# A transformer block's last MLP chunk: its first half also by seven block products, and the last outputs accumulated on product banks

## The chip, the cores and the metric

The kernel runs on one core of a Trainium2 chip. TensorE multiplies matrices out of the on-chip memory SBUF into eight banks of PSUM, VectorE and ScalarE work on both memories, GpSimd on SBUF alone, and each of them, like SyncE, can issue DMA transfers. Every engine works off its own queue in order; they meet only at semaphores. The metric is the device time of one execution in microseconds, the median of several runs.

## The reference

One decoder block on x of shape (1, 256, 1024) in float32: a gated pair of attention mixers, then an MLP with a squared ReLU, then a last normalization. The change touches only the MLP's end and what follows it:

```python
    h2 = rmsnorm(x, g_mlp[l])
    u = jax.nn.relu(jnp.einsum('bsd,df->bsf', h2, w_ff1[l]))
    x = x + jnp.einsum('bsf,fd->bsd', u * u, w_ff2[l])
return rmsnorm(x, g_final)
```

`w_ff1` is 1024 x 4096 and `w_ff2` 4096 x 1024.

## The kernel before

**Precision.** Every float32 operand is split into a high part (rounded to the format that TensorE multiplies fast, copied by ScalarE) and a low part (the rest, subtracted by VectorE). `product` issues three matmuls: high by high, high by low, low by high. So each weight tile passes from `raw` to `whi` (ScalarE) and `wlo` (VectorE) before TensorE can use it.

**MLP.** The hidden width of 4096 is cut into eight chunks of 512 (number 0 to 7; `FAST` is 7), each into two halves p of 256. For a half, `mlp_in` makes the 256 hidden columns, transposed, in bank `U_BANK` (48 matmuls of 256 columns; an "entry unit" below); ScalarE takes ReLU and square (`relu_square`) into `rows`. The way out is a product of a 256 x 256 left side (two blocks of rows by two of hidden columns: A11, A12, A21, A22) and a 256 x 1024 piece of `w_ff2` (B11 to B22, 512 columns wide). In chunks 1 to 6 it is made by seven block products instead of eight (Winograd's form of Strassen's scheme): VectorE forms sums of the left blocks (`left_sums`: S1 to S4), and sums of the weight blocks T1 to T4 are formed by accumulating DMAs on GpSimd's queue (`sum_blocks`: T1 and T3) and by VectorE (`block_sums`: T2 and T4). The seven products P1 to P7 accumulate in seven PSUM banks over all chunks and halves, so that the four output blocks are put together once at the end (`combine_banks`, `combine_rows`): c11 = x + P1 + P2, and with V = P6 - P1 and Q = V - P5: c12 = x + Q - P3, c21 = x + P4 + P7 - V, c22 = x + Q - P7. (In this kernel's signs; `p1_copy`, `v_sum` and `q_sum` hold P1, V and Q.)

**The last chunk.** Both halves of chunk 7 go out in the plain way, eight products each (`mlp_out_last`), into the four banks `ROW_BANK`. TensorE's order is: entry unit (7, 0), the seven products of (6, 1), entry unit (7, 1), then the plain products of both halves. While the entry unit (7, 1) runs, VectorE and ScalarE empty the seven product banks into `xs`.

**The end.** VectorE adds each finished output block to `xs` (`residual`), for c22 in the other direction (two quarters of 256 columns are put into PSUM ahead of the last matmuls, semaphore `pre_added`). ScalarE squares and sums the rows (`res_squares`, `squares`), GpSimd takes the power -1/2, and ScalarE and VectorE scale the rows (`final_act`, `gain`), which are stored. ScalarE's queue at the end reads:

```python
            res_squares(0, fin_res, SSQ_FIN)
            res_squares(1, fin_res, SSQ_FIN)
            final_act(0, 0)
            act.wait_ge(ff_done, 4)
            squares(ps[:, ROW_BANK[3], 0:QUART], QUART, SSQ_FIN + 3, prob[:, 3, 0:QUART])
            act.wait_ge(ff_done, 5)
            squares(tail_bank, QUART, SSQ_FIN + 4, prob[:, 3, QUART:HALF])
```

`final_act(0, 0)` needs the statistic of the first row tile, which VectorE sums (L1424) once the squares of residuals 0 and 1 are in. `u_low` (L1311) makes the low part of the last activations.

Of the kernel before, what the change touches and what calls it, by code (L numbers as in the profile page):

```python
# [103 lines left out]
PRODUCTS = ((P1, A11, B11), (P4, A22, T4), (P7, S3, T3), (P5, S1, T1), (P2, A12, B21), (P6, S2, T2), (P3, S4, B22))  # L104
FAST = FF_CHUNKS - 1
# [13 lines left out]
def hybrid_block(nc, x, g_mix, w_in, b_gate, g_cq, w_q_up, g_ckv, w_kv_up, w_o_a, w_o_b, w_out,  # L119
# [10 lines left out]
    with ExitStack() as ctx:  # L130
# [63 lines left out]
        tail_bank = ps[:, U_BANK, P:P + QUART]  # L194
# [106 lines left out]
        last_part = sem("last_part")  # L301
# [80 lines left out]
        def _(sp):  # L382
# [69 lines left out]
            load_w2(FAST, 1)  # L452
# [14 lines left out]
        def _(pool):  # L467
# [78 lines left out]
            pool.tensor_scalar(g_fin_row, g_fin_row, ROOT_D, None, ALU.mult).then_inc(gfin_ready, 1)  # L546
            pool.wait_ge(gfin_ready, 1)
# [16 lines left out]
        def _(act):  # L564
# [292 lines left out]
            def high_last(p):  # L857

                s, w = ff_landed(FAST, 2 + p), SLOT_W // 2
                act.wait_ge(w2_used, FAST * 2 + p - 1)  # L860
# [15 lines left out]
            def u_high(p):  # L876
                act.wait_ge(u_sq, FAST * 2 + p + 1)
                act.wait_ge(w2_used, FAST * 2 + p - 1)
                copy(left_hi_of[p][:, HALF:], left_raw[p][:, HALF:]).then_inc(uT_hi_done, 1)

            def mlp_chunk(c, first=False, last=False):
# [12 lines left out]
                if last:  # L894
                    high_last(0)
                    relu_square(c + 1, 0)
                else:
                    high_blocks(c + 1, 0)
                    high_t24(c + 1, 0)
                    relu_square(c + 1, 0)  # L900
                    high_t3(c + 1, 0)
# [53 lines left out]
        def _(dve):  # L955
# [249 lines left out]
            def residual(i, done, ready):  # L1205
# [3 lines left out]
                nc.vector.tensor_tensor(xr, ps[:, ROW_BANK[i], :], xr, ALU.add).then_inc(ready, 1)  # L1209
# [74 lines left out]
            def low_last(p):  # L1284
                s, w = (U_FF + 2 + p) % SLOTS, SLOT_W // 2
                for h in range(2):
                    dve.wait_ge(last_hi, 2 * p + h + 1)
                    nc.vector.tensor_tensor(wlo[:, s, h * w:(h + 1) * w], raw[:, s, h * w:(h + 1) * w],
                                            whi[:, s, h * w:(h + 1) * w].bitcast(F32),
                                            ALU.subtract).then_inc(last_lo, 1)  # L1290

            def left_sums(c, p):
# [9 lines left out]
                nc.vector.tensor_tensor(r[:, S4, :], r[:, S2, :], r[:, A12, :], ALU.subtract).then_inc(s_part, 1)  # L1302
# [21 lines left out]
            def combine_banks():  # L1324

                c11, c12, c21, c22 = (xs[:, t, n * HALF:(n + 1) * HALF] for t in range(TT) for n in range(2))
                dve.wait_ge(w2_used, 2 * FAST)
                dve.wait_ge(rows0_read, 4)
                nc.vector.tensor_tensor(c11, ps[:, P2, :], c11, ALU.add).then_inc(bank_read, 1)
                dve.wait_ge(p1_read, 1)  # L1330
                nc.vector.tensor_tensor(v_sum, ps[:, P6, :], p1_copy, ALU.subtract).then_inc(bank_read, 1)
                dve.wait_ge(bank_read, 2)
                nc.vector.scalar_tensor_tensor(out=q_sum, in0=ps[:, P5, :], scalar=-1.0, in1=v_sum, op0=ALU.mult,
                                               op1=ALU.add).then_inc(bank_read, 1)
                nc.vector.scalar_tensor_tensor(out=c12, in0=ps[:, P3, :], scalar=-1.0, in1=c12, op0=ALU.mult,
                                               op1=ALU.add).then_inc(bank_read, 1)
# [6 lines left out]
            def combine_rows():  # L1343
# [612 lines left out]
```

## Time and profile before

| what | value |
|---|---|
| median of 3 runs | 360.95 us (360.7 to 361.22) |
| the profiled execution | 361.16 us, its span 359.4 us |
| TensorE busy | 353.2 us, 98% of the span |
| VectorE busy | 286.0 us, 80% |
| ScalarE busy | 229.2 us, 64% |
| granted TensorE clock, mean | 0.999 of full |

The span is the part of the execution in which the engines' instructions lie; the rest is ahead of and behind it. Busy shares are means over stages: at the end of the program other engines decide than in its middle. A matmul's row gives the time from its start to a modelled end, and the rows of neighbours overlap, so the distance from start to start is its price.

### The profile page before, as it was taken

The numbers are of one execution on the slowest core, as the hardware profiler recorded it, in microseconds if no ns is written. First come the engines' busy times: TensorE is split into PE (matmuls) and PEld (weight loads), VectorE is DVE, ScalarE is ACT, GpSimd is POOL, SyncE is SP. The second block draws the span as 40 slices with busy tenths as digits, with TensorE's granted clock in tenths as the row PEclk, the third lists the DMA queues.
The fourth block names the chain that finished last, engine by engine and source line by source line (L and its number), as shares of the span: only waits on it lengthen the run. The fifth ranks groups of instructions, "written<-read, shape, count | busy, mean of one in ns | idle before, by whom it ended". The sixth has DMA issues, their size and how long they took to land.

```text
span 359.4 us, 5546 instructions
## 1 busy us (share of the span) xinstructions
PE 353.2 (98%) x2119; PEld 311.3 (87%) x2119; DVE 286.0 (80%) x402; ACT 229.2 (64%) x371; POOL 39.7 (11%) x61
## 2 busy tenths in 40 slices
PE   8999999999999999999999999999999999999994
PEld 8998889988888888888888999999999999999983
DVE  3878971789968747496687879999998898998585
ACT  4996445899675743182566567777668777665424
POOL 1242000000001000000022021111110111310001
PEclk9999999999999999999999999999999999999999
DMA  7998667491637245148076999999999999953003
GB/s 259 378 392 281 266 183 236 153 350 74 235 111 229 83 163 176 60 156 310 3 233 171 321 299 231 266 297 307 293 274 263 259 259 267 319 154 117 2 0 117
DMA packets 42197, 76.77 MB, mean 214 GB/s; under 512 B 1923, under 2 KB 19344, under 8 KB 41920
## 3 DMA queue, kind: packets, MB, share of 16 engines
q1 hardware_dynamic: 37840, 66.59, 53.8%
q0 software_dynamic: 4176, 9.64, 13.5%
q8 instruction: 13, 0.21, 0.2%
q10 hardware_dynamic: 160, 0.27, 0.2%
q14 instruction: 8, 0.07, 0.1%
HBM read 75.44 MB, written 1.05 MB: 213 GB/s over the span
## 4 chain that ended last, share of the span: by engine, by line
PE 98%; POOLq 0%; DVE 0%; issue 0%; DVEq 0%; ACT 0%; POOL 0%
PE ps L1455 30%; PE ps L1456 29%; PE ps L1457 29%; PE ps L1462 4%; PE ps L1677 2%; PE ps L1704 2%; PE ps L1562 1%; PE ps L1571 1%; PE ps L1600 0%; PE ps L1595 0%; PE ps L1605 0%; POOLq L130 0%; DVE qkT_b L1446 0%; DVEq L130 0%; ACT prob L586 0%
## 5 line engine op out<-in xcount | busy, mean ns | idle before, releaser
L566 ACT ACTIVATE whi<-raw 128x1024 fp32r<-128x1024 f32 (+3 forms) x127 | 118.8, 989 | 18.0 <-PE ps L1457 17.4
L964 DVE TENSOR_TENSOR wlo<-raw,whi 128x1024 fp32r<-128x1024 f32 (+1 forms) x56 | 64.0, 1186 | 14.9 <-ACT whi L566 14.9
L1455 PE MATMUL ps<-whi,xT_hi 128*128 128x512 f32 (+2 forms) x188 | 72.6, 386 | 0.0
L1457 PE MATMUL ps<-whi,xT_lo 128*128 128x512 f32 (+2 forms) x188 | 71.2, 379 | 0.0
L1456 PE MATMUL ps<-wlo,xT_hi 128*128 128x512 f32 (+2 forms) x188 | 71.1, 378 | 0.0
L1457 PE MATMUL ps<-xT_hi,wlo 128*128 128x256 f32 x224 | 63.4, 283 | 0.0
L1456 PE MATMUL ps<-xT_lo,whi 128*128 128x256 f32 x224 | 63.4, 283 | 0.0
L1455 PE MATMUL ps<-xT_hi,whi 128*128 128x256 f32 x224 | 63.3, 283 | 0.0
L1455 PE MATMUL ps<-whi,lat_hi 128*128 128x512 f32 (+1 forms) x124 | 47.6, 384 | 0.0
L1456 PE MATMUL ps<-wlo,lat_hi 128*128 128x512 f32 (+1 forms) x124 | 47.3, 382 | 0.0
L1457 PE MATMUL ps<-whi,lat_lo 128*128 128x512 f32 (+1 forms) x124 | 47.2, 381 | 0.0
L1456 PEld LDWEIGHTS ps<-xT_lo,whi 128*128 128x128 f32 x224 | 42.9, 192 | 0.6
L1455 PEld LDWEIGHTS ps<-xT_hi,whi 128*128 128x128 f32 x224 | 42.9, 192 | 0.5
L1457 PEld LDWEIGHTS ps<-xT_hi,wlo 128*128 128x128 f32 x224 | 42.9, 192 | 0.0
L1455 PEld LDWEIGHTS ps<-whi,xT_hi 128*128 128x128 f32 x188 | 35.3, 188 | 6.6 <-issue 0.5
L1457 PEld LDWEIGHTS ps<-whi,xT_lo 128*128 128x128 f32 x188 | 35.3, 188 | 6.4
L1456 PEld LDWEIGHTS ps<-wlo,xT_hi 128*128 128x128 f32 x188 | 35.4, 188 | 5.8
L1247 DVE TENSOR_TENSOR wlo<-raw,whi 128x1024 fp32r<-128x1024 f32 x28 | 33.9, 1219 | 0.4 <-ACT whi L566 0.4
L566 ACT ACTIVATE t_hi<-t_raw 128x1024 fp32r<-128x1024 f32 (+1 forms) x24 | 20.0, 838 | 19.2 <-DVE t_raw L1261 19.2
L1457 PEld LDWEIGHTS ps<-whi,lat_lo 128*128 128x128 f32 x124 | 23.3, 188 | 4.6
L1455 PEld LDWEIGHTS ps<-whi,lat_hi 128*128 128x128 f32 x124 | 23.4, 189 | 4.0 <-DVE ps L1430 0.2
L1456 PEld LDWEIGHTS ps<-wlo,lat_hi 128*128 128x128 f32 x124 | 23.4, 189 | 3.8
(165 smaller groups left out, 524.5 us busy)
## 6 DMA issues: line engine op xcount, KB each, us to landing
raw<-in_w_ff_dram SPq DMA_DIRECT2D x32, 1024.0 KB, 6.8
raw<-in_w_in_dram SPq DMA_DIRECT2D x14, 1024.0 KB, 6.3
raw<-in_w_out_dram SPq DMA_DIRECT2D x4, 1024.0 KB, 5.0
t_raw<-in_w_ff_dram SPq DMA_DIRECT2D x12, 256.0 KB, 7.7
raw<-in_w_ff_dram POOLq DMA_DIRECT2D x12, 256.0 KB, 4.8
t_raw<-in_w_ff_dram POOLq DMA_DIRECT2D x12, 256.0 KB, 7.1
gates<-in_b_gate_dram POOLq DMA_DIRECT2D x2, 1024.0 KB, 7.9
raw<-in_w_o_a_dram SPq DMA_DIRECT2D x2, 1024.0 KB, 5.2
```

Of the source, the lines that this page charges most:

```text
L566: return nc.scalar.activation(dst, src, ACT.Copy, scale=scale)
L964: nc.vector.tensor_tensor(wlo[:, s, h * w:(h + 1) * w], raw[:, s, h * w:(h + 1) * w], whi[:, s, h * w:(h + 1) * w].bitcast(F32), ALU.subtr ...
L1247: nc.vector.tensor_tensor(wlo[:, s, h * w:(h + 1) * w], raw[:, s, h * w:(h + 1) * w], whi[:, s, h * w:(h + 1) * w].bitcast(F32), ALU.subtr ...
L1455: nc.tensor.matmul(dst, a_hi, b_hi, start=start, stop=False, skip_group_check=on_sums)
L1456: nc.tensor.matmul(dst, a_hi, b_lo, start=False, stop=False, skip_group_check=on_sums)
L1457: return nc.tensor.matmul(dst, a_lo, b_hi, start=False, stop=stop, skip_group_check=on_sums)
L1462: m = nc.tensor.transpose(ps[0:width, bank, b * P:(b + 1) * P], src, ident[:, :])
L1562: nc.tensor.matmul(ps[:, bank, 0:P], warm[:, :], warm[:, :], start=True, stop=True)
L1571: return nc.tensor.transpose(ps[:, bank, col:col + P], xs[:, t, k * P:(k + 1) * P], ident[:, :])
L1677: m = nc.tensor.matmul(dst, q[:, t * P:(t + 1) * P], k[:, 0:keys], start=True, stop=True)
L1704: m = nc.tensor.matmul(ps[h % 2 * 64:h % 2 * 64 + 64, O_BANK[t], h // 2 * P:(h // 2 + 1) * P], v[:, kb, h * 64:(h + 1) * 64], rows[:, g % ...
```

## The change

The first half of chunk 7 gets the loads, sums and low parts that the halves before it have, and goes out by the seven products, onto the same banks (`mlp_products_last`, in the order P1, P6, P5, P7, P2, P3, P4). Four of them (P1, P6, P5, P7) are finished then, and each tells so by the semaphore `last_products`. The second half of chunk 7 stays plain: three of its outputs accumulate on top of the banks of P2, P3 and P4 (`OUT_BANK`), and the fourth in two quarters on the banks of P5 and P1 (`TAIL_BANK`), where VectorE has put x + Q - P7 (`pre_add`). For that the sign of S4 is turned in all chunks, so that P3 adds to c12. The second half's weights are loaded into the slot of the entry weights, its activations lie in `xT_hi` and `xT_lo`. The combining comes after the products, and ScalarE's and VectorE's loops run one chunk further. Cut to its core:

```diff
+LAST_PRODUCTS = tuple(PRODUCTS[i] for i in (0, 5, 3, 2, 4, 6, 1))
+OUT_BANK = (P2, P3, P4)
+TAIL_BANK = (P5, P1)
...
-                if 1 <= c < FAST:
+                if c:
                     sp.dma_start(t3_raw[:, p, :], w2_rows(c, p)[:, 0, HALF:D]).then_inc(t3_landed[p], 16)
...
-            load_w2(FAST, 1)
+            sp.wait_ge(w1_lo, 4 * FAST - 2)
+            sp.dma_start(ff_slot(0).rearrange("p (f n) -> p f n", f=2),
+                         w2_rows(FAST, 1)).then_inc(raw_landed[U_FF % SLOTS], 16)
...
             pool.tensor_scalar(g_fin_row, g_fin_row, ROOT_D, None, ALU.mult).then_inc(gfin_ready, 1)
+            sum_blocks(FAST, 0)
...
-            with act.Fori(2, FAST - 1) as c:
+            with act.Fori(2, FAST) as c:
                 mlp_chunk(c)
-            mlp_chunk(FAST - 1, last=True)
-            u_high(0)
-            act.wait_ge(w2_used, 2 * FAST)
+            lefts_high(FAST, 0)
+            high_last()
+            relu_square(FAST, 1)
+            u_high()
+            act.wait_ge(last_products, 1)
             copy(p1_copy, ps[:, P1, :]).then_inc(p1_read, 1)
-            high_last(1)
-            relu_square(FAST, 1)
-            u_high(1)
...
-                nc.vector.tensor_tensor(r[:, S4, :], r[:, S2, :], r[:, A12, :], ALU.subtract).then_inc(s_part, 1)
+                nc.vector.tensor_tensor(r[:, S4, :], r[:, A12, :], r[:, S2, :], ALU.subtract).then_inc(s_part, 1)
...
+            def pre_add():
+                dve.wait_ge(bank_read, 4)
+                for n in range(2):
+                    cols = slice(n * QUART, (n + 1) * QUART)
+                    nc.vector.tensor_tensor(tail[n], xs[:, 1, HALF + n * QUART:HALF + (n + 1) * QUART],
+                                            q_sum[:, cols], ALU.add).then_inc(pre_added, 1)
...
-            with dve.Fori(2, FAST - 1) as c:
+            with dve.Fori(2, FAST) as c:
                 mlp_chunk(c)
-            mlp_chunk(FAST - 1, last=True)
-            u_low(0)
+            left_sums(FAST, 0)
+            lefts_low(FAST, 0)
+            low_last(0)
+            low_last(1)
+            u_low()
             combine_banks()
-            low_last(1)
-            u_low(1)
-            combine_rows()
+            pre_add()
+            combine_rows(0)
+            combine_rows(1)
...
-            residual(0, ff_done, fin_res)
+            dve.wait_ge(comb_part, 1)
+            residual(0, ff_done, fin_res, OUT_BANK)
+            combine_rows(2)
             gain(0)
-            residual(1, ff_done, fin_res)
+            dve.wait_ge(comb_part, 2)
+            residual(1, ff_done, fin_res, OUT_BANK)
             gain(1)
...
+            def mlp_products_last():
+                pe.wait_ge(left_lo, 2 * FAST - 1)
+                pe.wait_ge(w2_lo, 8 * FAST - 4)
+                for bank, a, b in LAST_PRODUCTS:
+                    m = block_product(0, bank, a, b, False, bank not in OUT_BANK)
+                    if bank not in OUT_BANK:
+                        m.then_inc(last_products, 1)
...
             mlp_in_unit(FAST, 1)
+            mlp_products_last()
             pe.wait_ge(last_lo, 2)
             pe.wait_ge(uT_lo_done, 3)
-            mlp_out_last(0, 0, 0)
-            mlp_out_last(0, 0, 1)
-            mlp_out_last(1, 0, 0)
-            pe.wait_ge(last_lo, 4)
-            pe.wait_ge(uT_lo_done, 4)
-            mlp_out_last(0, 1, 0)
-            mlp_out_last(0, 1, 1)
-            mlp_out_last(1, 0, 1)
-            mlp_out_last(1, 1, 0)
-            mlp_out_last(1, 1, 1)
+            mlp_out_last(P2, 0, 0, HALF)
+            mlp_out_last(P3, 0, HALF, HALF)
+            mlp_out_last(P4, 1, 0, HALF)
+            pe.wait_ge(pre_added, 2)
+            mlp_out_last(TAIL_BANK[0], 1, HALF, QUART)
+            mlp_out_last(TAIL_BANK[1], 1, HALF + QUART, QUART)
```

VectorE's queue in the kernel before, from the low part of the last chunk's second-half weights on (L1288, both halves of the tile); L1311 is `u_low`, L1346 to L1349 the row combinations, L1209 a residual, L1415 a gain, L1424 the statistic:

```order
L1288 TENSOR_TENSOR wlo<-raw,whi 128x1024 x2
L1311 TENSOR_TENSOR lat_lo<-rows,lat_hi 128x512
L1346 TENSOR_TENSOR xs<-xs,t3_raw 128x512
L1347 TENSOR_TENSOR xs<-xs,t24_raw 128x512
L1348 TENSOR_TENSOR xs<-xs,t3_raw 128x512
L1349 TENSOR_TENSOR xs<-xs,t24_raw 128x512
L1209 TENSOR_TENSOR xs<-ps,xs 128x512
L1415 TENSOR_TENSOR qkT_b<-xs,qkT_b 128x512
L1209 TENSOR_TENSOR xs<-ps,xs 128x512
L1415 TENSOR_TENSOR qkT_b<-xs,qkT_b 128x512
L1424 SCALAR_TENSOR_TENSOR var<-ssq 128x1
```

The same queue in the changed kernel, from `u_low` (L1310) to residual 1 (the second L1210); L1329 is V, L1332 Q, L1335 and L1337 the two uses of P7, L1343 the pre-add, L1349 a row combination, L1414 a gain:

```order
L1310 TENSOR_TENSOR xT_lo<-rows,xT_hi 128x512
L1329 TENSOR_TENSOR t3_raw<-ps,t3_raw 128x512
L1332 SCALAR_TENSOR_TENSOR t24_raw<-ps,t3_raw 128x512
L1335 SCALAR_TENSOR_TENSOR xs<-ps,xs 128x512
L1337 TENSOR_TENSOR xs<-ps,xs 128x512
L1343 TENSOR_TENSOR ps<-xs,t24_raw 128x256 x2
L1349 TENSOR_TENSOR xs<-xs,t3_raw 128x512
L1349 TENSOR_TENSOR xs<-xs,t24_raw 128x512
L1210 TENSOR_TENSOR xs<-ps,xs 128x512
L1349 TENSOR_TENSOR xs<-xs,t3_raw 128x512
L1414 TENSOR_TENSOR qkT_b<-xs,qkT_b 128x512
L1210 TENSOR_TENSOR xs<-ps,xs 128x512
```

V, Q, the uses of P7 and the pre-add now stand behind `u_low`, and the row combination for c21 stands between residual 0 and its gain; before, seven such instructions stood ahead of L1288 and the pre-add behind the statistic.

On ScalarE, the kernel before ends its MLP like this (L566 is a copy with scale, L867 and L869 ReLU and square, L586 a square with a row sum):

```order
L566 ACTIVATE lat_hi<-rows 128x512
L566 ACTIVATE t3_raw<-ps 128x512
L566 ACTIVATE whi<-raw 128x1024 x2
L867 ACTIVATE prob<-ps 128x512
L869 ACTIVATE rows<-prob 128x512
L566 ACTIVATE lat_hi<-rows 128x512
L586 ACTIVATE prob,ssq<-xs 128x512 x2
L566 ACTIVATE qkT_b<-qkT_b,rstd 128x512
L586 ACTIVATE prob,ssq<-ps 128x256 x2
```

The changed kernel ends it like this (L573 is the copy, L874 and L876 ReLU and square, L593 the square with a row sum):

```order
L573 ACTIVATE lat_hi<-rows 128x896
L573 ACTIVATE whi<-raw 128x1024 x2
L874 ACTIVATE prob<-ps 128x512
L876 ACTIVATE rows<-prob 128x512
L573 ACTIVATE xT_hi<-rows 128x512
L573 ACTIVATE t3_raw<-ps 128x512
L593 ACTIVATE prob,ssq<-xs 128x512 x2
L573 ACTIVATE qkT_b<-qkT_b,rstd 128x512
L593 ACTIVATE prob,ssq<-ps 128x256 x2
```

The copy of P1 out of PSUM (`t3_raw<-ps`) has moved behind the last activations' high part; the order of the squares and of `final_act(0, 0)` (the copy with `rstd`) between them is unchanged.

## Rows read from the trace of the kernel before

**Rows 1.** The page, parts 1 and 4: busy times, and the chain's shares by engine.

```profile
PE 353.2 (98%) x2119; PEld 311.3 (87%) x2119; DVE 286.0 (80%) x402; ACT 229.2 (64%) x371; POOL 39.7 (11%) x61
...
PE 98%; POOLq 0%; DVE 0%; issue 0%; DVEq 0%; ACT 0%; POOL 0%
```

**Rows 2.** Timeline of TensorE: start, duration, line, operation, operands, shape.

```profile
337.23 0.28 PE L1455 MATMUL ps<-xT_hi,whi 128*128 128x256 f32 x1
...
342.99 0.40 PE L1455 MATMUL ps<-whi,lat_hi 128*128 128x512 f32 x1
...
352.54 0.30 PE L1455 MATMUL ps<-whi,lat_hi 128*128 128x256 f32 x1
...
353.87 0.28 PE L1457 MATMUL ps<-whi,lat_lo 128*128 128x256 f32 x1
```

**Rows 3.** Timeline of VectorE, 328 to 340 us.

```profile
328.83 2.35 DVE L1288 TENSOR_TENSOR wlo<-raw,whi 128x1024 fp32r<-128x1024 f32 x2
...
338.06 0.69 DVE L1331 TENSOR_TENSOR t_raw<-ps,t_raw 128x512 f32<-128x512 f32 x1
338.79 0.69 DVE L1333 SCALAR_TENSOR_TENSOR t_raw<-ps,t_raw 128x512 f32<-128x512 f32 x1
339.40 0.68 DVE L1335 SCALAR_TENSOR_TENSOR xs<-ps,xs 128x512 f32<-128x512 f32 x1
```

**Rows 4.** Timeline of VectorE, 345 to 357 us; in brackets idle time before.

```profile
345.15 0.69 DVE L1311 TENSOR_TENSOR lat_lo<-rows,lat_hi 128x512 fp32r<-128x512 f32 x1 [0.88 <-ACT lat_hi L566]
345.76 0.68 DVE L1346 TENSOR_TENSOR xs<-xs,t_raw 128x512 f32<-128x512 f32 x1
...
349.48 0.69 DVE L1415 TENSOR_TENSOR qkT_b<-xs,qkT_b 128x512 f32<-128x512 f32 x1
350.09 0.68 DVE L1209 TENSOR_TENSOR xs<-ps,xs 128x512 f32<-128x512 f32 x1
...
351.56 0.16 DVE L1424 SCALAR_TENSOR_TENSOR var<-ssq 128x1 f32<-128x1 f32 x1
351.64 0.76 DVE L1430 TENSOR_TENSOR ps<-ps,xs 128x256 f32<-128x256 f32 x2
...
355.67 0.88 DVE L1446 SCALAR_TENSOR_TENSOR qkT_b<-ps,rstd,qkT_b 128x256 f32<-128x256 f32 x2 [0.71 <-POOL rstd L556]
```

**Rows 5.** Timeline of ScalarE, 337 to 355 us.

```profile
337.43 0.60 ACT L566 ACTIVATE t_raw<-ps 128x512 f32<-128x512 f32 x1 [2.86 <-PE ps L1457]
...
344.48 0.63 ACT L566 ACTIVATE lat_hi<-rows 128x512 fp32r<-128x512 f32 x1
...
352.53 0.72 ACT L566 ACTIVATE qkT_b<-qkT_b,rstd 128x512 f32<-128x512 f32 x1 [1.00 <-POOL rstd L549]
353.46 0.38 ACT L586 ACTIVATE prob<-ps 128x256 f32<-128x256 f32 x1 [0.21 <-PE ps L1457]
...
354.18 0.38 ACT L586 ACTIVATE prob<-ps 128x256 f32<-128x256 f32 x1 [0.24 <-PE ps L1457]
354.46 0.19 ACT L586 ACTIVATION_READ_ACCUMULATOR prob<-ps 128x1 f32 x1
354.55 0.71 ACT L566 ACTIVATE qkT_b<-qkT_b,rstd 128x512 f32<-128x512 f32 x1
```

**Rows 6.** Timeline of GpSimd, 351 to 356 us.

```profile
351.87 0.56 POOL L549 TENSOR_TENSOR rstd<-var,neg_half 128x1 f32<-128x1 f32 x1 [35.85 <-DVE var L1424]
354.80 0.21 POOL L553 TENSOR_TENSOR var<-ssq,var 128x1 f32<-128x1 f32 x1 [2.36 <-ACT prob L586]
```

**Rows 7.** DMA issues, 285 to 360 us: queue, count, KB each, median us to landing.

```profile
raw<-in_w_ff_dram SPq DMA_DIRECT2D x7, 1024.0 KB, 7.1
raw<-in_w_ff_dram POOLq DMA_DIRECT2D x3, 256.0 KB, 4.8
t_raw<-in_w_ff_dram POOLq DMA_DIRECT2D x3, 256.0 KB, 6.9
```

**Rows 8.** Timeline of SyncE's queue: the load of chunk 7's first-half weights.

```profile
314.85 0.37 SPq L421 DMA_DIRECT2D raw<-in_w_ff_dram  x1
```

More of the change, by code:

```diff
@@ L874, in lefts_high, with u_high, mlp_chunk @@
                 copy(left_hi_of[p][:, 0:LEFTS], left_raw[p][:, 0:LEFTS]).then_inc(left_hi, 1)
[L876 to L881, printed above, removed]
+            def u_high():
+                act.wait_ge(u_sq, 2 * FAST + 2)
+                copy(u_last_hi, left_raw[1][:, HALF:]).then_inc(uT_hi_done, 1)
+            def mlp_chunk(c, first=False):
                 if first:
@@ L893, in mlp_chunk @@
                 lefts_high(c, 1)
[L894 to L901, printed above, removed]
+                high_blocks(c + 1, 0)
+                high_t24(c + 1, 0)
+                relu_square(c + 1, 0)
+                high_t3(c + 1, 0)
             relu(0, 0)
@@ L1203, in _, with residual @@
             turned_low(3, mT_hi, mT_lo, 1, 1, 0.5)
-            def residual(i, done, ready):
+            def residual(i, done, ready, banks=ROW_BANK):
                 t, n = divmod(i, 2)
@@ L1208, in residual @@
                 xr = xs[:, t, n * HALF:(n + 1) * HALF]
-                nc.vector.tensor_tensor(xr, ps[:, ROW_BANK[i], :], xr, ALU.add).then_inc(ready, 1)
+                nc.vector.tensor_tensor(xr, ps[:, banks[i], :], xr, ALU.add).then_inc(ready, 1)
             def h_norm(t):
@@ L1324, in combine_banks @@
             def combine_banks():
-                c11, c12, c21, c22 = (xs[:, t, n * HALF:(n + 1) * HALF] for t in range(TT) for n in range(2))
-                dve.wait_ge(w2_used, 2 * FAST)
+                c21, c22 = (xs[:, 1, n * HALF:(n + 1) * HALF] for n in range(2))
                 dve.wait_ge(rows0_read, 4)
-                nc.vector.tensor_tensor(c11, ps[:, P2, :], c11, ALU.add).then_inc(bank_read, 1)
                 dve.wait_ge(p1_read, 1)
+                dve.wait_ge(last_products, 2)
@@ L1357, in square, with mlp_chunk @@
                     .then_inc(u_sq, 1)
-            def mlp_chunk(c, first=False, last=False):
+            def mlp_chunk(c, first=False):
                 left_sums(c, 0)
@@ L1374, in mlp_chunk @@
                 low_w1(c + 1, 1, (1,))
-                if last:
-                    low_last(0)
-                else:
-                    block_sums(c + 1, 0)
-                    low_w2(c + 1, 0)
+                block_sums(c + 1, 0)
+                low_w2(c + 1, 0)
             def u_rows_low(t):
@@ L1443, in _ @@
             dve.wait_ge(fin_rstd, 2)
-            for n, src in enumerate((ps[:, ROW_BANK[3], 0:QUART], tail_bank)):
+            for n, src in enumerate(tail):
                 cols = slice(HALF + n * QUART, HALF + (n + 1) * QUART)
@@ L1843, in mlp_in_unit, with block_product @@
                 mlp_in(p).then_inc(u_done, 1)
-            def mlp_products(c, p, first=False, end=False):
-                s = (U_FF + 2 + p) % SLOTS
-                pe.wait_ge(left_lo, c * 2 + p - 1)
-                pe.wait_ge(w2_lo, c * 8 + 4 * p - 4)
-                for bank, a, b in PRODUCTS:
+            def block_product(p, bank, a, b, start=False, stop=False):
+                s, a = (U_FF + 2 + p) % SLOTS, slice(a * P, (a + 1) * P)
+                if b < T3:
+                    w = slice(b * HALF, (b + 1) * HALF)
+                    b_hi, b_lo = whi[:, s, w], wlo[:, s, w]
+                elif b == T3:
+                    b_hi, b_lo = t3_hi[p], t3_lo[p]
+                else:
+                    w = slice((b - T2) * HALF, (b - T2 + 1) * HALF)
+                    b_hi, b_lo = t24_hi[p][:, w], t24_lo[p][:, w]
+                return product(ps[:, bank, :], left_hi_of[p][:, a], left_lo_of[p][:, a], b_hi, b_lo, start, stop)
@@ L1862, in mlp_products @@
-                    m = product(ps[:, bank, :], left_hi_of[p][:, a], left_lo_of[p][:, a], b_hi, b_lo, first, end)
-                m.then_inc(w2_used, 1)
+                    m = block_product(p, bank, a, b, first)
+                if part.stop == 7:
+                    m.then_inc(w2_used, 1)
+            def mlp_products_last():
[5 more added lines that the diff above has]
+                        m.then_inc(last_products, 1)
@@ L1905, in _, with mlp_chunk @@
                         m.then_inc(rows0_done, 1)
-            def mlp_chunk(c, first=False, end=False):
+            def mlp_chunk(c, first=False):
                 mlp_in_unit(c, 1)
```

111 lines of the change are left out of this document (42 added, 69 removed).

## The prediction

> **What bounds the kernel now.** I read the page first: TensorE is busy for 98% of the span, and 98% of the chain that ended last is its matmuls; all other engines share the last 2% [rows 1]. So any matmul removed from the steady part is worth its pitch, and the only stretch where something else decides is the end. The timeline of TensorE shows the pitch there: the last entry unit (48 matmuls of 256 columns) runs from 337.23 to 342.99, the 42 output matmuls of 512 columns from 342.99 to 352.54, which is 9.55/42 = 0.227 us each, and the twelve of 256 columns start every 0.121 us; the last starts at 353.87 [rows 2].
>
> After 353.87 the end is a relay. ScalarE squares the last quarter at 354.18, GpSimd adds and takes the power from 354.80, VectorE scales from 355.67, and the stores follow to 359.4 [rows 4 to 6]. What the reader is to see in the ScalarE rows is that its queue is in order: `final_act(0, 0)` stands ahead of the two squares of the last tile. It starts at 352.53, takes 0.72, and the square behind it then waits 0.21 us for TensorE [rows 5]. So before the change TensorE decides, but the branch through VectorE, the row statistic and `final_act(0, 0)` is only 0.21 us behind.
>
> **What is removed.** The first half of the last chunk goes from eight block products (24 matmuls of 512) to seven (21). Three matmuls at 0.227 make 0.68 us, and TensorE would be done that much earlier: the last quarter starts at 353.19 instead of 353.87.
>
> **What moves, and its cover.** The sum loads and preparation of that half are new: the 256 KB load of the tile for T3, two accumulating loads on GpSimd's queue, two block sums and the low parts on VectorE. The first-half load goes out at 314.85 as before [rows 8]; with 7.1 us for 1 MB, then 4.8 and 6.9 us for the accumulating loads [rows 7], the sums are there at about 327 and 330. VectorE is free for them from 328.83, where it now does the old low parts [rows 3]. Its work until TensorE asks at 342.99 is then two 512-wide sums (0.73 and 0.61), three 1024-wide subtractions at half of 2.35, one of 512 (0.61), three narrow left sums (at most 0.61 each), one low part of 896 columns (about 1.0) and the two low parts of the other half (2.35): at most 10.7 of 14.2 us, by estimate from [rows 3]. ScalarE's copy of the same width is the shorter one (0.60 against 0.69 [rows 3, 5]). On GpSimd nothing stands behind the new loads until the power at 351.87 [rows 6]. I cost all of this at nothing; without the cover it would be a stall of TensorE one for one. The second-half load into the entry slot goes out earlier than before, so it costs nothing either.
>
> **What moves into the tail.** Here is the cost. Before, the combining of the seven product banks (seven VectorE instructions with 512 columns, of which three are shown) ran under the entry unit [rows 2, 3]. Now the products are only made from 342.99 on, and VectorE takes them behind `u_low`, the low part of the last activation, which starts at 345.15 in both (it hangs on the end of the entry unit, which does not move) [rows 4]. Two pitches price the queue: 0.73 us where an instruction waits for the one before it, 0.61 where it does not (338.06, 338.79, 339.40) [rows 3]; SBUF alone goes at the same 0.61 (349.48 to 350.09) [rows 4]. Two quarters of 256 columns take 0.76 together, the second starting 0.34 after the first [rows 4]. Added up in the new order:
>
> - `u_low` 345.15; V sum 345.76 (ScalarE's copy of P1 follows its 0.63 us at 344.48 and takes 0.60, so it ends at about 345.7 [rows 5]; P6 is finished by 344.5);
> - Q sum, which waits for V: 346.49; the two uses of P7: 347.10 and 347.71 (P7 is done at about 345.9);
> - the two pre-added quarters, which wait for all four: 348.43 and 348.77;
> - the row combinations of c11 and c12: 349.11 and 349.71;
> - residual 0: 350.31; combination of c21: 350.91; gain 0: 351.51; residual 1: 352.12.
>
> Before, residual 1 starts at 350.09 [rows 4]. It is 2.03 us later, and TensorE is not to blame: its second output is finished at 342.99 + (21 + 12) x 0.227 = 350.5. The pre-added quarters are ready at about 349.2 while TensorE wants them at 342.99 + 39 x 0.227 = 351.85, so they hold up nobody.
>
> Of the prices, the only form that the trace does not show is the pre-add with both inputs from SBUF and the result in PSUM. The two lie between nothing (residual 1 at 351.44) and two 512-wide instructions at 0.61 (352.66); I take the present pre-add, 256 columns from PSUM and SBUF to PSUM [rows 4], as its nearest row. With the wait price of 0.12 at three more places residual 1 comes at 352.5, with none at all at 351.9.
>
> From residual 1 on the relay is as before. The statistic of row tile 0 follows it by 1.47 us (350.09 to 351.56), GpSimd by 0.31 more, and `final_act(0, 0)` starts at 352.53 + 2.03 = 354.56 [rows 4 to 6]. The squares of the last tile now stand behind it in ScalarE's queue, although TensorE finished before: the first at 354.56 + 0.62 = 355.18 (0.72 less the 0.10 by which an instruction there starts ahead of its forerunner's end, 354.46 + 0.19 against 354.55), the second a pitch of 0.37 later (354.18 to 354.55) at 355.55 [rows 5]. It was at 354.18: the end is **1.37 us later**. In other words, of the 2.03 us the two squares give back 0.31 and 0.35, because they no longer wait for TensorE. GpSimd's add, the power, VectorE's scaling and the stores follow as before.
>
> **The sum.** The 0.68 us saved on TensorE do not reach the end; the 1.37 us added behind `u_low` do. The profiled execution took 361.16 us beside a span of 359.4; the span becomes 360.8. The median shown is 360.95, 0.21 below the profiled one, and 360.95 + 1.37 = 362.3.
>
> The Trainium skill ("VectorE: DVE Perf Modes", section "The DRAIN you can't avoid") says that a semaphore between VectorE instructions costs nothing beyond the drain that they have anyway. The trace shows 0.12 us for it (0.73 against 0.61) [rows 3], so the measurement decides. By the page, the two waits in the chain would be free and the time would be 0.24 us less, 362.1.
>
> **Rivals.**
> 1. *The end follows TensorE* (faster). The 0.68 us come through and the kernel takes 360.3. For it speaks that TensorE owns 98% of the chain. It needs residual 1 by 350.07, 3.43 before the second square: then the second square can start at 353.50, when TensorE has its last quarter. Against it: the queue of eleven VectorE instructions between `u_low` and residual 1 would have to take 4.3 us instead of 6.4, or 0.39 us each on average with rows at 0.61. 5%.
> 2. *The tail loses about what TensorE gains* (no change, 360.3 to 361.6, say 361.4). VectorE's queue would have to be 0.7 to 1 us shorter than the pitches say, for instance because instructions with SBUF inputs run closer together when ScalarE and DMA are quiet. The stretch from 345 to 350, where no transfer runs, still shows 0.61 [rows 4]. 9%.
> 3. *TensorE also starves* (slower still, 363.1 to 364.5). The accumulating loads come after GpSimd's scaling of the final gain and share the DMA engines with the second-half load, now early. If the prepared sums came after 342.99, the products would be late, and past about 1.2 us (the room that V and Q sum have behind `u_low`) the tail with them. It needs the loads to be some 7 us later than their rows. 5%.
> 4. The forecast, 81%, with 361.8 to 362.9 as its own range (the chain's bounds above, and 0.25 us between runs).
>
> **Range and chances.** 361.5 to 363.1 takes in the bounds of the chain and the near edges of rivals 2 and 3. A difference of 0.2%, 0.72 us here, is about what can be told from no change. Slower by more: forecast and rival 3, 86%, with the lower edge of the forecast inside; same: 8%; faster: 6%.
>
> **What the profile of the changed kernel would show.** TensorE's last quarter starts near 353.2 and its busy time falls by about 0.7 us. `u_low` still starts at 345.15. Behind it stand eleven VectorE instructions without a gap, residual 1 at about 352.1. In the chain that ended last TensorE's part stops at about 343 instead of 354, and VectorE has some 7 us in it. ScalarE's squares start behind `final_act(0, 0)` with no wait for TensorE. I am wrong if VectorE waits for TensorE anywhere between residual 0 and residual 1, if `u_low` has moved, or if TensorE is idle at 342.99.

## The result, and the profile of the changed kernel

The changed kernel took 362.35 us in the median of 6 runs (361.96 to 362.76), beside 360.89 us (360.62 to 361.22) for the kernel before, run between them: a ratio of 1.0041 [1.0031, 1.0051], 1.46 us slower. The prediction was 362.3 us, with slower as its likeliest outcome.

The profiled execution of the changed kernel took 362.26 us, its span is 360.5 us, the granted clock 0.996 of full. Its page, busy times and the chain's shares by engine:

```profile
PE 352.1 (98%) x2116; PEld 310.4 (86%) x2116; DVE 288.4 (80%) x405; ACT 230.8 (64%) x373; POOL 41.9 (12%) x63
...
PE 95%; DVE 2%; ACT 1%; issue 0%; POOL 0%; POOLq 0%; DVEq 0%; ACTq 0%
```

Three matmuls are gone and TensorE is busy for 1.1 us less than in [rows 1], yet its share of the chain fell from 98% to 95%. The timeline of TensorE, first matmul of the products and last one of all, which answer to [rows 2]:

```profile
342.58 0.40 PE L1454 MATMUL ps<-whi,lat_hi 128*128 128x512 f32 x1
...
352.76 0.28 PE L1456 MATMUL ps<-whi,xT_lo 128*128 128x256 f32 x1
```

It starts its last matmul 1.11 us before the 353.87 of [rows 2]: 0.41 of that because this whole execution ran 0.41 us earlier at 342.58 (the last section tells where that comes from), and 0.70 because of the three matmuls. VectorE's timeline behind the last entry unit answers to [rows 4]:

```profile
344.74 0.69 DVE L1310 TENSOR_TENSOR xT_lo<-rows,xT_hi 128x512 fp32r<-128x512 f32 x1 [4.56 <-ACT xT_hi L573]
345.35 0.68 DVE L1329 TENSOR_TENSOR t_raw<-ps,t_raw 128x512 f32<-128x512 f32 x1
346.06 0.69 DVE L1332 SCALAR_TENSOR_TENSOR t_raw<-ps,t_raw 128x512 f32<-128x512 f32 x1
346.67 0.68 DVE L1335 SCALAR_TENSOR_TENSOR xs<-ps,xs 128x512 f32<-128x512 f32 x1
347.27 0.68 DVE L1337 TENSOR_TENSOR xs<-ps,xs 128x512 f32<-128x512 f32 x1
347.99 0.77 DVE L1343 TENSOR_TENSOR ps<-xs,t_raw 128x256 f32<-128x256 f32 x2
348.66 1.29 DVE L1349 TENSOR_TENSOR xs<-xs,t_raw 128x512 f32<-128x512 f32 x2
349.87 0.68 DVE L1210 TENSOR_TENSOR xs<-ps,xs 128x512 f32<-128x512 f32 x1
350.47 0.68 DVE L1349 TENSOR_TENSOR xs<-xs,t_raw 128x512 f32<-128x512 f32 x1
351.07 0.68 DVE L1414 TENSOR_TENSOR qkT_b<-xs,qkT_b 128x512 f32<-128x512 f32 x1
351.67 0.68 DVE L1210 TENSOR_TENSOR xs<-ps,xs 128x512 f32<-128x512 f32 x1
...
353.14 0.16 DVE L1426 SCALAR_TENSOR_TENSOR var<-ssq 128x1 f32<-128x1 f32 x1
...
355.30 0.16 DVE L1437 SCALAR_TENSOR_TENSOR var<-ssq 128x1 f32<-128x1 f32 x1 [0.65 <-ACT prob L593]
355.37 0.69 DVE L1440 TENSOR_TENSOR qkT_b<-xs,qkT_b 128x512 f32<-128x512 f32 x1
356.77 0.88 DVE L1445 SCALAR_TENSOR_TENSOR qkT_b<-ps,rstd,qkT_b 128x256 f32<-128x256 f32 x2 [0.71 <-POOL rstd L563]
```

No row from 345.35 to 351.67 has a bracket: VectorE is never idle between `u_low` (344.74) and residual 1 (351.67), and nothing there waits for TensorE. These 6.93 us were 4.94 in [rows 4]. ScalarE's timeline, from its last ReLU (which stands right behind the last entry unit) to the squares, answers to [rows 5]:

```profile
342.78 0.60 ACT L874 ACTIVATE prob<-ps 128x512 f32<-128x512 f32 x1 [4.10 <-PE ps L1456]
...
354.11 0.72 ACT L573 ACTIVATE qkT_b<-qkT_b,rstd 128x512 f32<-128x512 f32 x1 [1.00 <-POOL rstd L556]
354.74 0.36 ACT L593 ACTIVATE prob<-ps 128x256 f32<-128x256 f32 x1
...
355.10 0.37 ACT L593 ACTIVATE prob<-ps 128x256 f32<-128x256 f32 x1
```

The two squares follow `final_act(0, 0)` (354.11) without a bracket, where in [rows 5] each waited 0.21 to 0.24 us for TensorE. TensorE's last matmul is by then two microseconds old. GpSimd's timeline at the end answers to [rows 6]:

```profile
353.45 0.56 POOL L556 TENSOR_TENSOR rstd<-var,neg_half 128x1 f32<-128x1 f32 x1 [29.92 <-DVE var L1426]
355.70 0.41 POOL L560 TENSOR_TENSOR var<-ssq,var 128x1 f32<-128x1 f32 x1 [1.68 <-ACT prob L593]
356.19 0.55 POOL L563 TENSOR_TENSOR rstd<-var,neg_half 128x1 f32<-128x1 f32 x1
```

The add took 0.41 us instead of 0.21 [rows 6]. The chain of waits that ended last shows the hand-over in order of time (start, length, engine, output, line):

```profile
342.62 0.13 PE ps L1456
342.78 0.61 ACT prob L874
343.41 0.64 ACT rows L876
344.07 0.64 ACT xT_hi L573
344.74 0.50 DVE xT_lo L1310
...
351.75 0.61 DVE xs L1210
352.39 0.73 ACT prob L593 x2
353.14 0.17 DVE var L1426
```

TensorE leaves the chain at 342.75 and never comes back; from 344.74 to 352.36 the chain is VectorE's.

**One measure for all runs.** The spans of the profiled executions differ by up to a microsecond before anything that the change touches; the difference arises in their first 10 us, and from there to ScalarE's last ReLU all thirteen profiles take 332.97 to 333.00 us (last section). So what the change costs lies behind that ReLU. I measure what the change touches from the start of that last ReLU, which TensorE's last entry unit releases, to the start of VectorE's last scaling (the last row above), and call it the tail. In the kernel before the ReLU's row is

```profile
343.19 0.60 ACT L867 ACTIVATE prob<-ps 128x512 f32<-128x512 f32 x1 [3.26 <-PE ps L1457]
```

and the scaling starts at 355.67 [rows 4]: a tail of 12.48 us. In the changed kernel it is 356.77 - 342.78 = 13.99, **1.51 us more**, beside 1.46 between the medians. The tail stands for the end of the program: the span ends 3.65 to 3.73 us behind the start of that scaling in all profiles but e7 and e9 (4.02 and 3.95) and e8 (6.18).

### The profile page after: what moved, and what is told of

Same layout as the page of the kernel before. It is cut to its first block, busy times and chain, and to the rows that moved or that the text cites. A ratio compares the mean times of both kernels' runs of the same rounds, so it can differ in the third digit from the quotient of the medians.

```text
span 360.5 us, 5581 instructions
## 1 busy us (share of the span) xinstructions
PE 352.1 (98%) x2116; PEld 310.4 (86%) x2116; DVE 288.4 (80%) x405; ACT 230.8 (64%) x373; POOL 41.9 (12%) x63
## 4 chain that ended last, share of the span: by engine, by line
PE 95%; DVE 2%; ACT 1%; issue 0%; POOL 0%; POOLq 0%; DVEq 0%; ACTq 0%
PE ps L1454 28%; PE ps L1456 28%; PE ps L1455 28%; PE ps L1461 4%; PE ps L1676 2%; PE ps L1703 2%; PE ps L1561 1%; PE ps L1570 1%; ACT prob L593 0%; DVE xs L1349 0%; DVE xs L1210 0%; PE ps L1594 0%; DVE ps L1343 0%; PE ps L1599 0%; PE ps L1604 0%
## 5 line engine op out<-in xcount | busy, mean ns | idle before, releaser
L573 ACT ACTIVATE whi<-raw 128x1024 fp32r<-128x1024 f32 (+3 forms) x127 | 118.8, 988 | 19.1 <-PE ps L1456 17.1
L1454 PE MATMUL ps<-whi,xT_hi 128*128 128x512 f32 (+3 forms) x198 | 76.1, 385 | 0.0
L1456 PE MATMUL ps<-whi,xT_lo 128*128 128x512 f32 (+3 forms) x198 | 74.7, 377 | 0.0
L1455 PE MATMUL ps<-wlo,xT_hi 128*128 128x512 f32 (+3 forms) x198 | 74.6, 377 | 0.0
L1454 PEld LDWEIGHTS ps<-whi,xT_hi 128*128 128x128 f32 x198 | 37.2, 188 | 6.8 <-issue 0.5
L1454 PE MATMUL ps<-whi,lat_hi 128*128 128x512 f32 (+1 forms) x110 | 42.6, 388 | 0.0
L1455 PE MATMUL ps<-wlo,lat_hi 128*128 128x512 f32 (+1 forms) x110 | 42.4, 385 | 0.0
L1456 PE MATMUL ps<-whi,lat_lo 128*128 128x512 f32 (+1 forms) x110 | 42.3, 384 | 0.0
L573 ACT ACTIVATE t_hi<-t_raw 128x1024 fp32r<-128x1024 f32 (+1 forms) x26 | 21.7, 838 | 19.9 <-DVE t_raw L1262 19.9
L533 POOL DMA_DIRECT2D raw<-in_w_ff_dram x13 | 11.5, 882 | 112.0 <-DMA raw<-in_w_ff_dram 112.0
L1456 PEld LDWEIGHTS ps<-whi,lat_lo 128*128 128x128 f32 x110 | 20.7, 188 | 4.1
L1455 PEld LDWEIGHTS ps<-wlo,lat_hi 128*128 128x128 f32 x110 | 20.8, 189 | 3.4
```

The source lines that it names most:

```text
L533: pool.dma_start(raw[:, s, HALF:2 * HALF], rows_of[:, 0, 0:HALF], accum_op=ALU.add)\
L573: return nc.scalar.activation(dst, src, ACT.Copy, scale=scale)
L1454: nc.tensor.matmul(dst, a_hi, b_hi, start=start, stop=False, skip_group_check=on_sums)
L1455: nc.tensor.matmul(dst, a_hi, b_lo, start=False, stop=False, skip_group_check=on_sums)
L1456: return nc.tensor.matmul(dst, a_lo, b_hi, start=False, stop=stop, skip_group_check=on_sums)
```

## The experiments

Two theories were to be told apart, beside the rival that TensorE waits for the new sums: (A) the tail is longer because VectorE's queue behind `u_low` is longer, and the squares stand behind `final_act(0, 0)` in ScalarE's queue; (B) the end still follows TensorE, which starves or runs slower. All ratios are against the kernel before, run on the same chip between them; "by the tail" is 1 plus the difference of the tail to 12.48, over 361 us.

| kernel | tail, us | ratio by the tail | ratio measured |
|---|---|---|---|
| changed kernel | 13.99 | 1.0042 | 1.0041 [1.0031, 1.0051] |
| changed kernel again (a2) | 13.99 | 1.0042 | 1.0048 [1.0035, 1.0061] |
| sum loads cut (e4) | 13.99 | 1.0042 | 1.0035 [1.0025, 1.0046] |
| before, plus three instructions (e5) | 13.79 | 1.0036 | 1.0045 [1.0031, 1.0059] |
| c11 early (e1) | 13.38 | 1.0025 | 1.0016 [1.0007, 1.0025] |
| squares first (e2) | 13.38 | 1.0025 | 1.0011 [1.0002, 1.0021] |
| both (e6) | 12.77 | 1.0008 | 1.0017 [1.0006, 1.0028] |
| no row combinations (e3) | 12.65 | 1.0005 | 0.9999 [0.9988, 1.0010] |
| before again (c0) | 12.48 | 1.0000 | 1.0004 [0.9992, 1.0016] |
| both, and reordered (e7, e9) | 12.20 | 0.9992 | 1.0008 [0.9992, 1.0025], 0.9996 [0.9983, 1.0009] |
| e7 with the gains last (e8) | 11.77 | 0.9980 | one run, 362.56 beside 361.69 us |

The tail repeats to the hundredth between executions of one kernel (12.48 twice, 13.99 twice, 12.20 twice), while the ratios carry about 0.1% either way; e2's tail gives 1.0025, just outside its measured interval. So the ratios tell the changed kernel, e4 and e5 from before, and e1, e2, e3 and e6 from the changed kernel (their intervals end at 1.0028 or below, its two begin at 1.0031 and 1.0035). The finer steps, of one edit against another, only the tails tell.

**e1, one instruction into the idle time ahead of `u_low`.** c11 = x + P1 + P2 needs only P1 ahead of the last output, and VectorE is idle for 4.56 us ahead of `u_low`.

```diff
+            dve.wait_ge(rows0_read, 4)
+            dve.wait_ge(last_products, 1)
+            nc.vector.tensor_tensor(xs[:, 0, 0:HALF], ps[:, P1, :], xs[:, 0, 0:HALF], ALU.add).then_inc(comb_part, 1)
             u_low()
             combine_banks()
             pre_add()
-            combine_rows(0)
             combine_rows(1)
```

The edit also makes ScalarE's copy of P1 wait for this instruction (`act.wait_ge(comb_part, 1)`), which costs nothing: the copy starts 1.83 us behind the ReLU with it and without it (345.50 - 343.67, 344.61 - 342.78).

> The row combination of c11 (x + P1) moves out of VectorE's queue behind u_low into the idle time ahead of it (VectorE waits 4.56 us there in the changed kernel), read straight from the bank of P1. Theory (VectorE's queue behind u_low sets the end, one for one): residual 1 comes 0.6 us earlier, the time falls from 362.35 by 0.6 to 361.75. Rival (TensorE or the new loads set the end): no change, 362.35. Rival (ScalarE's order alone sets it, whatever VectorE does): no change, 362.35.

Measured: tail 13.38, 0.61 less. VectorE's timeline in e1:

```profile
344.43 0.69 DVE L1407 TENSOR_TENSOR xs<-ps,xs 128x512 f32<-128x512 f32 x1 [3.37 <-PE ps L1459]
345.63 0.69 DVE L1311 TENSOR_TENSOR xT_lo<-rows,xT_hi 128x512 fp32r<-128x512 f32 x1 [0.50 <-ACT xT_hi L573]
...
351.96 0.68 DVE L1211 TENSOR_TENSOR xs<-ps,xs 128x512 f32<-128x512 f32 x1
```

`u_low` stands where it stood against the ReLU (345.63 - 343.67 = 1.96, as 344.74 - 342.78), and residual 1 comes 6.33 instead of 6.93 us behind it. One instruction out of the queue is worth its pitch of 0.60, at the end of the kernel too.

**e2, the squares ahead of `final_act(0, 0)`.**

```diff
             res_squares(1, fin_res, SSQ_FIN)
-            final_act(0, 0)
             act.wait_ge(ff_done, 4)
...
+            final_act(0, 0)
             final_act(0, 1)
```

> Only ScalarE's order changes: the two squares of the last quarters stand ahead of the scaling of row tile 0, which stood ahead of them. Theory: the squares then wait for TensorE alone (its last quarter ends near 353.0) and the end is set by VectorE's own queue up to the sum of the row statistic, some 0.6 to 0.7 us earlier than now: 361.7. Rival (the wait behind the scaling is not on the path): no change, 362.35. If ScalarE's order were all of the loss, the time would fall to that of TensorE's end, 360.3.

Measured: tail 13.38, 0.61 less. ScalarE's first of the two squares in e2, and GpSimd's add:

```profile
353.56 0.36 ACT L593 ACTIVATE prob<-ps 128x256 f32<-128x256 f32 x1
```

```profile
355.46 0.57 POOL L560 TENSOR_TENSOR var<-ssq,var 128x1 f32<-128x1 f32 x1 [0.91 <-DVE var L1437]
```

The first square starts 10.25 us behind the ReLU instead of 11.96, 1.71 earlier. It has no bracket: it follows the square of residual 1 in ScalarE's queue, and the wait for TensorE that was expected of it is not there. The end gains only 0.61: the add is now released by VectorE's statistic of row tile 1 (L1437), which stands behind residual 2 and its row sum in VectorE's queue. So ScalarE's order is one link of the chain, and VectorE's queue is at once the next.

**e3, without three row combinations.** The combinations for c11, c12 and c21 and their waits are taken out:

```diff
-            combine_rows(0)
-            combine_rows(1)
...
-            combine_rows(2)
```

> Leaves out the three row combinations (P1 into c11, Q into c12, V out of c21), so these three output blocks lack these terms. Theory: three times 0.6 us less in VectorE's queue; residual 1 then waits for TensorE's second output (near 350.4 in the trace of the changed kernel), so about 1.3 of the 1.8 us come through: 361.0. Rival (loads or TensorE's feed): 362.35.

Measured: tail 12.65, 1.34 less. VectorE's timeline in e3:

```profile
349.31 0.69 DVE L1210 TENSOR_TENSOR xs<-ps,xs 128x512 f32<-128x512 f32 x1 [0.24 <-PE ps L1450]
```

Three instructions are 1.80 us, of which 1.34 come through. Residual 0 now waits for TensorE, as one sees in the bracket, and starts 4.25 us behind `u_low` where the shorter queue alone would have it at 3.93; gain 0, which now stands right behind it and needs its result, follows after 0.73 instead of 0.60. The expectation had the size right, but put the wait at residual 1. So with the queue that much shorter VectorE does come to wait for TensorE. That speaks for A, and against B in the kernel as changed, where no such bracket stands.

**e4, the new sum loads cut to 8 columns.**

```diff
-            sum_blocks(FAST, 0)
+            sum_blocks(FAST, 0, 8)
```

> The two accumulating loads of the last chunk's first half move 8 columns instead of 512 (so its block sums are wrong outside these); everything else stands. Theory (the new loads lie under cover): no change, 362.35 within 0.2%. Rival (the loads or what they feed make TensorE or VectorE late): faster by what they cost, up to 1.4 us, 361.0.

Measured: the tail stays at 13.99. The accumulating loads cost nothing. TensorE does not starve on anything else either: in the changed kernel's trace it is busy without a break from 328 to 350 us. So theory B's starving is out.

**e5, the kernel before with three more VectorE instructions** behind `u_low`, each of 512 columns:

```diff
             u_low(1)
+            for dst in (rows[:, 0, :], rows[:, 2, :], t24_raw[:, 1, :]):
+                nc.vector.tensor_tensor(dst, v_sum, q_sum, ALU.add)
             combine_rows()
```

> The kernel before with three more VectorE instructions of 512 columns behind u_low (sums into tiles that nobody reads), TensorE and all loads untouched. Theory (the price is VectorE's queue behind u_low): 1.8 us more queue, less the 0.5 us that VectorE waits for TensorE's first output there, so residual 1 and the two pre-added quarters, for which TensorE waits, come 1.3 us later, and so does the end: ratio 1.0037. Rival (the changed kernel is slower because of its loads, its matmul order or its longer loops): 1.000.

Measured: tail 13.79, 1.31 more, and slower by 1.0045 [1.0031, 1.0059], without a product changed. The three instructions take 1.80 us, of which 0.50 fall into a wait that residual 0 had in the kernel before, in VectorE's timeline:

```profile
348.75 0.69 DVE L1209 TENSOR_TENSOR xs<-ps,xs 128x512 f32<-128x512 f32 x1 [0.50 <-PE ps L1457]
```

But the way is another. TensorE's timeline in e5:

```profile
353.39 0.39 PE L1457 MATMUL ps<-whi,lat_hi 128*128 128x256 f32 x1 [1.08 <-DVE ps L1432]
```

Here the pre-add stands behind the statistic and comes so late that TensorE waits 1.08 us for it; the squares then wait for TensorE. So e5 shows that room behind `u_low` was short already, and that 1.80 us put into it cost 1.3; it does not copy the changed kernel's last leg.

**e6, e1 and e2 together.**

> The changed kernel with both repairs, c11 ahead of u_low and ScalarE's squares first. Theory: VectorE's queue up to the sum of the row statistic is what is left, so both gains add: 0.6 + 0.6, ratio 1.0007, from the last ReLU to the last scaling 12.8 us. If they were two views of one wait, they would not add: ratio 1.0024, 13.4 us.

Measured: tail 12.77, which is 13.99 less 0.61 twice, so the two edits add up. The second square now starts 10.29 us behind the ReLU and waits 0.20 us for TensorE, but the add still waits for VectorE's statistic of row tile 1. The ratio of 1.0017 is higher than the 1.0007 that I expected, with 1.0006 at the interval's edge.

**e7, and e9 the same again: e6 with VectorE's tail reordered.** What the statistics need goes first, the products with the gain behind it:

```diff
             combine_rows(2)
-            gain(0)
             dve.wait_ge(comb_part, 2)
             residual(1, ff_done, fin_res, OUT_BANK)
-            gain(1)
+            gain(0)
+            dve.wait_ge(comb_part, 3)
+            residual(2, ff_done, fin_res, OUT_BANK)
             dve.wait_ge(ssq_done, 12)
...
                                            op1=ALU.add).then_inc(fin_part, 1)
+            gain(1)
```

> Both repairs, and VectorE's gain of the first block moved behind residual 1, residual 2 ahead of the first statistic, and the second gain behind the sum of the row statistic. Theory: two instructions of 0.6 and some 0.3 less ahead of that sum, until TensorE's last quarter decides: 11.9 us from the last ReLU to the last scaling, against 12.5 in the kernel before; ratio 0.9984, so the 0.68 us saved on TensorE come through. Rival (TensorE's seven products bring nothing at the end in any order): not below 1.000.

> e7 once more, beside a control. If its tail of 12.2 us against 12.5 is what counts, the ratio is 0.9992; if the e7 ratio of 1.0008 was right, 1.0008. The part of the run from ScalarE's twelfth row to its last ReLU is 333.0 us in all profiles so far, so what is left is the spread of the first 10 us.

Measured: tail 12.20 in both, 0.28 less than before, not the 0.6 expected of e7; and in time no difference from before that could be told, so e7's expected ratio of 0.9984 was a miss. ScalarE's second square and GpSimd's rows in e7:

```profile
353.77 0.38 ACT L593 ACTIVATE prob<-ps 128x256 f32<-128x256 f32 x1 [0.24 <-PE ps L1459]
```

```profile
353.32 0.93 POOL L556 TENSOR_TENSOR rstd<-var,neg_half 128x1 f32<-128x1 f32 x1 [28.07 <-DVE var L1430]
354.39 0.29 POOL L560 TENSOR_TENSOR var<-ssq,var 128x1 f32<-128x1 f32 x1
354.76 0.89 POOL L563 TENSOR_TENSOR rstd<-var,neg_half 128x1 f32<-128x1 f32 x1
```

As in e6, the square waits for TensorE again and starts 10.29 us behind the ReLU, against 354.18 - 343.19 = 10.99 before: TensorE's saving, measured as 0.70, does arrive here. But GpSimd's add and power take 0.29 and 0.89 us, where they took 0.21 [rows 6] and 0.55, so 0.42 us of the 0.70 are given back. They end 0.05 and 0.41 us behind the VectorE products that they start beside (last section).

**e8, e7 with the gain products behind the last scaling.**

```diff
-            gain(1)
-            nc.vector.tensor_tensor(final_rows[:, 1, 0:HALF], xs[:, 1, 0:HALF], g_fin_row[:, 0:HALF],
-                                    ALU.mult).then_inc(fin_scaled, 1)
...
                                                op0=ALU.mult, op1=ALU.mult).then_inc(fin_rows, 1)
+            gain(1)
+            nc.vector.tensor_tensor(final_rows[:, 1, 0:HALF], xs[:, 1, 0:HALF], g_fin_row[:, 0:HALF],
+                                    ALU.mult).then_inc(fin_scaled, 1)
```

> As e7, but VectorE's second gain and the product of the last tile with the gain row stand behind the last scaling instead of beside GpSimd's add and power. Theory of e7's missing 0.3 us: GpSimd's power took 0.89 instead of 0.56 us because VectorE read two SBUF operands beside it; here it takes 0.56 again, and VectorE's last scaling starts 11.8 to 11.9 us after the last ReLU instead of 12.2 (the whole then ends later, since ScalarE waits for the two products). Rival (the power is slow for another reason, its place or its input): 0.9 us again, 12.2.

Measured: tail 11.77. GpSimd's timeline in e8:

```profile
353.77 0.19 POOL L560 TENSOR_TENSOR var<-ssq,var 128x1 f32<-128x1 f32 x1
354.03 0.55 POOL L563 TENSOR_TENSOR rstd<-var,neg_half 128x1 f32<-128x1 f32 x1
```

With VectorE's products gone from beside them, the add and the power have their old lengths. The tail is 0.71 less than in the kernel before, so TensorE's 0.70 now reach the last scaling in full: with the queue behind `u_low`, ScalarE's order and GpSimd's delay all taken away, nothing of the loss is left at that point. ScalarE now waits for the late products, in its timeline:

```profile
356.13 1.33 ACT L573 ACTIVATE qkT_b<-qkT_b,rstd 128x512 f32<-128x512 f32 x2 [1.68 <-DVE qkT_b L1417]
```

so the kernel as a whole gains nothing from it: the span ends 17.95 us behind the ReLU's start, against 16.21 in the kernel before.

**a2 and c0, the changed kernel and the kernel before once more**, each as a run of its own beside the kernel before.

> The changed kernel itself, beside the others on one chip. Both theories: a ratio to the kernel before of 1.004, and 14.0 us from ScalarE's last ReLU (right behind the last entry unit) to VectorE's last scaling, where the kernel before has 12.5.

> The kernel before against itself: ratio 1.000, and its distance from 1.000 shows what the comparisons here can tell.

Measured: tails of 13.99 and 12.48, to the hundredth those of the first profiles, and the ratios of the table. The control's interval reaches from 0.9992 to 1.0016, which is how far a ratio here can be trusted.

## Why the prediction was right

**TensorE's saving.** Predicted 0.68 us, measured 0.70 (353.87 - 352.76 less the shift of 0.41). It does not reach the end, as predicted: in the changed kernel the squares come two microseconds after the last matmul starts. Rival 1, an end that follows TensorE, is out for the kernel as changed; only with both queues shortened or reordered (e6, e7, e9) does the saving get as far as the second square, which then starts 10.29 us behind the ReLU instead of 10.99.

**The cover.** The sum loads go out at 321.71 and 322.32, and all of VectorE's preparation is done at 340.2, 2.4 us ahead of TensorE's first product and 4.56 ahead of `u_low`. GpSimd's queue and VectorE's in the changed kernel:

```profile
321.71 0.90 POOL L533 DMA_DIRECT2D raw<-in_w_ff_dram  x1 [5.33 <-DMA raw<-in_w_ff_dram]
322.32 1.21 POOL L536 DMA_DIRECT2D t_raw<-in_w_ff_dram  x1
```

```profile
328.99 0.69 DVE L1260 TENSOR_TENSOR t_raw<-raw 128x512 f32<-128x512 f32 x1
...
337.82 2.35 DVE L1288 TENSOR_TENSOR wlo<-raw,whi 128x1024 fp32r<-128x1024 f32 x2
```

Costed at nothing, and e4 shows it to be nothing; rival 3 is out.

**The queue behind `u_low`.** Predicted 6.97 us from `u_low` to residual 1, measured 6.93, with `u_low` where it was (345.15 less 0.41 is 344.74). The pair of pre-adds with SBUF inputs, the one form that I had to bound, takes 0.67 from start to the next instruction (347.99 to 348.66), where I took 0.68. The two waits inside the chain are there: 0.71 from V to Q (345.35 to 346.06) and 0.72 from the second use of P7 to the pre-add (347.27 to 347.99), against 0.60 and 0.61 for the rest. The Trainium skill ("VectorE: DVE Perf Modes", section "The DRAIN you can't avoid") measured eight copies, with a semaphore after each and with one only behind the last, and found that "the semaphore costs nothing extra here". For the instructions of this kernel that is not borne out. With the two waits at nothing the prediction's sum would have been 6.73, and the stretch measured 6.93. Rival 2, a shorter queue, is out.

**The relay up to the squares.** The second square starts 355.10 - 342.78 = 12.32 us behind the ReLU instead of 10.99: 1.33 more, predicted 1.37. Of the 0.04 that is missing, residual 1 has all: it comes 1.99 us later (8.89 behind the ReLU for 6.90) where 2.03 was predicted. e1, e2 and e3 each take one link away and give back what its rows say.

**The one term that was mis-sized** is the last sentence of that part, "GpSimd's add, the power, VectorE's scaling and the stores follow as before". From the second square to the last scaling it is 356.77 - 355.10 = 1.67 us, before 355.67 - 354.18 = 1.49: 0.18 more, in GpSimd's add (0.41 for 0.21). The add ends 0.05 us behind VectorE's product of two SBUF operands in the changed kernel (356.11 and 356.06), and 0.06 behind it in the kernel before (355.01 and 354.95), where the product's row is

```profile
354.27 0.68 DVE L1441 TENSOR_TENSOR qkT_b<-xs,qkT_b 128x512 f32<-128x512 f32 x1
```

So what moved is the product. It starts 0.09 us behind the second square before (354.27 - 354.18) and 0.27 behind it now (355.37 - 355.10), because the statistic in front of it (L1437, 355.30) waits 0.65 us for the first square's row sum. These are the 0.18. Together it is 1.33 + 0.18 = 1.51 in the tail where I had 1.37; between the medians it is 1.46.

**The time.** 360.95 + 1.37 = 362.3, measured 362.35. That the two meet so closely is partly luck: the increase was 1.46 between the medians and not 1.37, and the kernel before came out at 360.89 over six runs, 0.06 below the median of three that the sum starts from. The profiled span came out at 360.5 and not at the 360.8 predicted, because this execution was 0.41 us ahead at 342.58: 359.4 + 1.51 - 0.41.

**What stays open.** In e7 and e9 the last scaling starts 0.28 us earlier than before, yet their spans end 16.22 and 16.15 us behind the ReLU, against 16.21 and 16.20 in the kernel before and c0, which is the same within the tenth to which spans are given. SyncE's stores in e9 start at 355.27 where in c0 the first go out at 353.79, so more of them are issued close together at the end; whether this takes the 0.2 to 0.3 us was not tried.

## What to carry to other kernels

Work taken off the engine that has 98% of the chain pays only where that engine still ends the chain: a saving in the last few microseconds must be set against the queue of the engine behind it, counted instruction by instruction from the last value that both versions have in common. Moving work behind that value costs its full pitch (0.60 us each here), less what falls into a wait that the queue already had (e5's 1.80 us became 1.31), and the same instruction costs nothing in the idle time ahead of it, as e1 shows. And with in-order queues, each reordering of a tail has to be followed through all the engines, since the next queue is often a few tenths behind (e2's 1.71 us became 0.61).

## What the runs showed of the hardware

**In the profiled executions, the spread sits in the first 10 us.** A good mark is one of ScalarE's first weight copies; in its timelines of the kernel before and of the changed one it reads

```profile
10.20 0.55 ACT L566 ACTIVATE whi<-raw 128x384 fp32r<-128x384 f32 x1
```

```profile
9.80 0.55 ACT L573 ACTIVATE whi<-raw 128x384 fp32r<-128x384 f32 x1
```

Over all thirteen profiles this row starts between 9.80 and 10.79 us, and from it to the last ReLU it is 332.97 to 333.00 us in each of them (343.19 - 10.20 = 332.99; 342.78 - 9.80 = 332.98). Where in the first 10 us the spread comes from was not followed. Of two profiled executions of kernels that differ only at the end, the spans may differ by a microsecond for what happened at the start: 359.4 and 360.5 differ by 1.1 where the tail says 1.51.

**A one-column GpSimd instruction that starts beside a VectorE instruction with two SBUF operands ends only behind it.** With nothing of that kind beside them the add takes 0.19 us (e5, e8) and the power 0.55 (the second one of e5, of e8 and of the changed kernel). In the other eleven profiles the add starts while VectorE's product of two SBUF operands runs, and it ends 0.04 to 0.06 us behind the product's end in all of them, whether it started early in it (0.57 long in e2 and e6), in its middle (0.41 in the changed kernel) or near its end (0.29 in e7, 0.21 in the kernel before). In e2 the product's row is

```profile
355.29 0.68 DVE L1440 TENSOR_TENSOR qkT_b<-xs,qkT_b 128x512 f32<-128x512 f32 x1
```

and the add ends at 355.46 + 0.57 = 356.03. The power behaves alike: in the five cases in which it starts beside such an instruction (two each in e7 and e9, the first power of e8) it takes 0.89 to 0.94 and ends 0.41 to 0.43 behind that instruction's end. e8 moved the two products away and had 0.19 for the add and 0.55 for the second power. Beside VectorE instructions that read one operand from PSUM the power kept its 0.56 (351.87 in the kernel before, 353.45 in the changed one). It looks as if GpSimd waited for the other instruction's end and did the rest of its own work after it. The ends of the rows say so; a run that varied only the product's start was not made.
